# A two-layer hybrid decoder trunk on one core: the start rearranged, the S5 bursts spread, the LRU projection in three products

## The chip, the cores and the metric

The kernel runs on one core of a Trainium2 chip. Times are microseconds (us) of the whole program on the device; the figure compared is the median of several runs. The profile is one execution, with a record of each instruction.

## The reference, cut to what matters

Two pre-norm residual layers work on 256 tokens of width 1024, in fp32. Each layer normalises x, multiplies it by one wide input matrix, and feeds four token mixers: a gated linear recurrence (LRU), a diagonal state-space model (S5), retention, and sparse attention (NSA). Each mixer's output passes a SiLU gate and a branch projection; sigmoid weights merge the four, and one output projection is added to x.

```python
def hybrid_layer(x, norm_g, w_in, ...):
    h = rms_norm(x, norm_g)
    proj = jnp.einsum('bsd,de->bse', h, w_in)
    u_lru, u_s5, qkv_ret, q_nsa, kv_nsa, bg_nsa, gate_paths, merge = split_columns(proj, IN_SIZES)
    y_lru = rg_lru_mixer(u_lru, lru_conv_w, lru_conv_b, lru_wa, lru_ba, lru_wx, lru_bx, lru_lambda)
    y_s5 = s5_mixer(u_s5, s5_lambda_re, s5_lambda_im, s5_b_re, ..., s5_w_glu, s5_b_glu)
    ...
    ys = ys * jax.nn.silu(gate_paths.reshape(bsz, s, N_BRANCH, BRANCH_W))
    branch = jnp.einsum('bsnw,nwd->bsnd', ys, w_branch)
    merged = jnp.sum(jax.nn.sigmoid(merge.reshape(bsz, s, N_BRANCH, d)) * branch, axis=2)
    return x + jnp.einsum('bsd,de->bse', merged, w_out)
```

In the S5 mixer the states follow h[t] = a h[t-1] + B u[t] with complex a, and y = Re(C h) + D u.

## The kernel before, in words

**Chunks and units.** The weights come as 36 chunks (`CHUNKS`, L45), each of some 512 output columns, cut into units of two 128-row blocks (512 KB). A unit is numbered in the order of `UNITS`: u_s5 has units 0 to 3, cmp 4 to 7, u_lru 8 to 11, ret_v 12 to 15, nsa_kv 16 to 19, gate_s5 20 to 23, gate_lru 24 to 27. The chunks ck and cv are 2 MB each, have no units, and go into the buffers `merged` and `mt` (`load_cw1`, L583).

**Three products.** Most chunks are "split": ScalarE copies a unit of `raw` (4 buffers) to `w_hi` in a shorter fp32 format (`cast_units`, L711), VectorE or GpSimd subtracts to get the rest, `w_lo` (`split_lo`, L676 on GpSimd and L1274 on VectorE), and TensorE adds three products, hi*hi, hi*lo and lo*hi (`split_product`, L1692). Chunks in `NATIVE` (L72: cmp and u_lru) are multiplied as plain fp32 from `raw` and `h_full`; each such product stands as two instructions in the trace. `LO_ON_VECTOR` (L76) lists the chunks whose low halves VectorE makes; of the others GpSimd makes them.

**Queues.** Each engine runs its list in the order written. SyncE (SP) issues all weight loads: unit u is loaded when unit u-4 has been read, which is its low half for a split unit and TensorE's reading for a native one (L640). The two halves of `proj` in PSUM are used in turn by the chunks, so a chunk waits until the chunk two before it has been copied out (`evacuated`, L1709). For gate_s5 that means: until nsa_kv has been copied out.

**The S5 work.** For each half h of the channels VectorE builds input kernels (`make_w`), rotation angles (`angles`) and output kernels (`make_v`); ScalarE spreads them into block form (`spread_w`, `spread_v`), takes sines (`trig`) and copies out transposes (`keep_wT`, `keep_v0`). TensorE transposes (`turn_w`), computes the inputs of the states (`state_inputs`, 128 small matmuls), the kernels inside a stretch of four tokens (`chunk_kernels`, 32), and the outputs (`own_outputs`, 64, and `state_outputs`, 128). VectorE runs the recurrence (`scan_in`, `scan_steps`, `scan_out`). `angles(1)` comes after `scan_out(0)` since it writes over what that reads, and ScalarE's `trig(1)` waits for `angles(1)`. On ScalarE these lines follow one another, and the change leaves them as they are (L878 to L887):

```python
cast_units(UNIT_END[CHUNK["gate_s5"]])
trig(1)
act.wait_ge(chunk_done, ch("nsa_kv"))
...                                   # six copies out of nsa_kv, the last tells evac("nsa_kv")
spread_v(1)
```

**TensorE's order around the change** (L1898 to L1936): u_s5, turn_c, cmp, u_lru first half, turn_w(0,0), turn_w(0,1), transposes of cmp, u_lru second half, state_inputs(0), chunk_kernels(0), ret_v with turn_w(1,0) in its middle, turn_w(1,1), nsa_kv, state_inputs(1), own_outputs(0), state_outputs(0), ck, gate_s5 first half, chunk_kernels(1), hidden_T, gate_s5 second half, own_outputs(1), state_outputs(1), cv, gate_lru, merge_s5_0 and so on.

**The start.** ScalarE squares x with a sum, GpSimd takes the inverse root, VectorE scales an identity matrix by it (`scaled_identity`, L561), and TensorE multiplies x by that in plain fp32, which scales and turns x at once (`turn_x`, L566). ScalarE copies the result out twice, as `h_hi` and `h_full`, and VectorE subtracts them to get `h_lo` (L1167).

Of the kernel before, what the change touches and what calls it, by code (L numbers as in the profile page):

```python
# [16 lines left out]
P = 128  # L17
D = 1024
T = 256
# [52 lines left out]
NATIVE = ("cmp", "u_lru")  # L72
# [18 lines left out]
def vector_splits(upto):  # L91
# [14 lines left out]
    "dec_ready": 2, "diag_done": 2, "dt_exp": 1, "dt_rows": 1, "evacuated0": 16, "evacuated1": 16, "gate_tanh": 2,  # L106
    "h_done": 2, "hfull_done": 8, "hhi_done": 8, "hi_done": 100, "hidT_done": 2, "hid_arg": 1, "hid_ready": 1,
    "hid_tanh": 1, "hid_tm_ready": 2, "hlo_done": 8, "kcT_done": 1, "kcT_ready": 1, "kc_ready": 1, "kern_ready": 2,
    "kp_done": 2, "lam_abs": 1, "lam_exp": 1, "lo_done": 56, "lru_act": 16, "lru_m2": 1, "lru_mm": 1,
    "lru_sqrt": 1, "mT_done": 2, "mag_arg": 1, "mag_exp": 1, "mhi_done": 2, "mlo_done": 2, "mt_free": 6,  # L110
    "nT_done": 2, "nT_ready": 2, "nk_read": 1, "noT_done": 1, "no_cmp": 1, "nq_read": 1, "nrope_ready": 2,
    "out_token": 2, "qkT_done": 2, "qkT_ready": 2, "raw_loaded0": 448, "raw_loaded1": 448, "raw_loaded2": 448,
    "raw_loaded3": 448, "rnT_done": 1, "rn_ready": 1, "ro_done": 4, "rope_ready": 2, "rrstd": 1, "rs_done": 4,
    "rs_ready": 4, "rstd": 2, "rvar": 1, "sq": 4, "th_ready": 1, "th_sin": 3, "trig_done": 6, "u_ready": 1,
    "unit_used": 73, "v0_ready": 1, "v_ready": 2, "var": 2, "vbd_ready": 1, "vecT": 2, "vec_ready": 1,
    "vectors_loaded": 208, "vk_ready": 2, "vlo_done": 44, "wT_done": 4, "wT_ready": 4, "w_ready": 2,
    "wbd_ready": 2, "wl_loaded": 64, "xT_done": 4, "x_half": 3, "xc_ready": 1, "y_done": 2, "y_ready": 2,
    "yg_hi": 4, "yg_lo": 4, "yg_ready": 4, "yr_ready": 1, "z_arg": 1, "z_hi": 1, "z_lo": 1, "z_ready": 1,
    "z_tanh": 1}
# [62 lines left out]
def hybrid_trunk(nc, a, out):  # L182
# [4 lines left out]
    with ctx:  # L187
# [52 lines left out]
        diag = sb("diag", [P, TT, P])  # L240
# [129 lines left out]
        sq, var, rstd, diag_done = (sem(n) for n in ("sq", "var", "rstd", "diag_done"))  # L370
# [168 lines left out]
        def squares(half, t):  # L539

            e = slice(512 * half, 512 * half + 512)
            nc.scalar.activation(merged[:, t, e], x[:, t, e], ACT.Square,
                                 accum_out=st[:, 4 + 2 * half + t:5 + 2 * half + t]).then_inc(sq, 1)

        def mean_of_first_half(dve, l, link):

            Layer(dve, l).wait_ge(sq, TT if l else 2 * TT)
            link(nc.vector.tensor_scalar(st[:, 0:2], st[:, 4:6], 1.0 / D, EPS, ALU.mult, ALU.add))

# [11 lines left out]
        def scaled_identity(dve, l, t):  # L561

            Layer(dve, l).wait_ge(rstd, t + 1)
            nc.vector.tensor_scalar(diag[:, t, :], ident, st[:, 2 + t:3 + t], None, ALU.mult).then_inc(diag_done, 1)

        def turn_x(pe, l, t):  # L566

            Layer(pe, l).wait_ge(diag_done, t + 1)
            for k in range(KD):
                at = (k % 2) * T + t * P  # L570
# [6 lines left out]
        with nc.Block() as block:  # L577
            for l in range(DEPTH):
                @block.sync
                def _(queue):  # L580
# [15 lines left out]
                    if l == 0:  # L596
                        queue.dma_start(x[:, 0, :], a["x"][0][0:P, :]).then_inc(x_loaded[0], 16)
                        queue.dma_start(const[:, 0:P], a["constants"][:, 0:P]).then_inc(ident_loaded, 16)
                        queue.dma_start(x[:, 1, :], a["x"][0][P:T, :]).then_inc(x_loaded[1], 16)
                        sp.wait_ge(cleared, 1)  # L600
                        load_vectors(queue, 0, VECTORS_A)
                        prefetch(0)
                        prefetch(1)
                        queue.dma_start(const[:, P:N_CONST], a["constants"][:, P:N_CONST]).then_inc(const_loaded, 16)
                        prefetch(2)
                        prefetch(3)
# [10 lines left out]
                    cw1_at = {UNIT_END[CHUNK["ret_v"]] + 1: "ck", UNIT_END[CHUNK["gate_s5"]] + 2: "cv"}  # L617
# [36 lines left out]
                def _(pool):  # L654
# [7 lines left out]
                    if l == 0:  # L662
                        pool.memset(diag[:, 0, :], 0.0)
# [38 lines left out]
                def _(scalar):  # L702
# [54 lines left out]
                    if l == 0:  # L757
                        parameters(0)
                        cast_input(0, 0)
                        cast_input(0, 1)  # L760
                    for k in range(KD):
                        if k % 2 == 0:
                            act.wait_ge(xT_done, k // 2 + 1)
                        run(h_hi[:, k, :], M[:, k // 2, (k % 2) * T:(k % 2 + 1) * T], ACT.Copy, hhi_done,
                            scale=vec[:, V_NORM + k:V_NORM + k + 1])
                    if l == 0:
                        cast_input(0, 2)
                        cast_input(0, 3)
                    for k in range(KD):
                        run(h_full[:, k, :], M[:, k // 2, (k % 2) * T:(k % 2 + 1) * T], ACT.Copy, hfull_done,  # L770
                            scale=vec[:, V_NORM + k:V_NORM + k + 1])
                    def trig(h):
# [126 lines left out]
                    cast_units(UNIT_END[CHUNK["gate_s5"]] + 2)  # L899
                    hidden_turned(0, "ck")  # L900
# [49 lines left out]
                    gate_chunk("s5")  # L950
                    keep_y(1)
                    next_cast("cv")
                    hidden_rows(1, "cv")
                    hidden_turned(1, "cv")
# [108 lines left out]
                def _(vector):  # L1063
# [11 lines left out]
                    def parameters_a(s):  # L1075
# [6 lines left out]
                        v.tensor_scalar(S(11), lam_r, -1e-4, None, ALU.min)  # L1082
                        stage.wait_ge(dt_exp, 1)
# [64 lines left out]
                    if l == 0:  # L1148
                        mean_of_first_half(vector, 0, link)
                        for t in range(TT):  # L1150
                            mean_square(vector, 0, t)
                        expand_dt(vector, 0)
                        vector.wait_ge(ident_loaded, 16)
                        keep_vectors(vector, 0)
                        for t in range(TT):
                            scaled_identity(vector, 0, t)
                        parameters_a(0)
                        parameters_b(0)
                        vector.wait_ge(const_loaded, 16)
                        input_lo(0, 0)  # L1160
                        input_lo(0, 1)
                        parameters_c(0)
                    input_lo(l, 2)
                    input_lo(l, 3)
                    if l:
                        parameters_c(l)
                    for k in range(0, KD, 2):  # L1167
                        dve.wait_ge(hhi_done, k + 2)
                        dve.wait_ge(hfull_done, k + 2)
# [992 lines left out]
```

## Time and profile before

| | us |
|---|---|
| median of three runs (761.28 to 762.99) | 762.28 |
| the profiled execution | 762.22 |
| its span, first to last instruction | 760.4 |
| TensorE busy | 740.1 (97% of the span) |
| VectorE, ScalarE, GpSimd busy | 486.6, 418.8, 304.3 |

The span is cut from the first instruction to the last, so 1.8 us of the execution lie around it. Busy shares are means over all stages; matmuls overlap in the records, so the time that one takes is best read from the chain of waits, where a piece names a line, a count and a length.

### The profile page before, as it was taken

What the parts mean: (1) busy time and instruction counts of PE and PEld (TensorE: products, weight loads), DVE (VectorE), ACT (ScalarE), POOL (GpSimd) and SP (SyncE); (2) the same over time, 40 slices, a digit from 0 to 9 for tenths busy, and PEclk for the clock granted to TensorE, in tenths of its full rate; (3) what the DMA queues carried; (4) which work ended last, traced back from release to release, by engine and by line L of the source; (5) the groups of instructions that cost most, each with busy time, mean ns of one, the idle gap of its engine ahead of it and who ended that gap; (6) DMA issues with size and microseconds to landing.
All of it is one profiled execution on the core that took longest, in us unless ns stands there. A gap on an engine that the chain in (4) does not pass through costs nothing.

```text
span 760.4 us, 14637 instructions
## 1 busy us (share of the span) xinstructions
PE 740.1 (97%) x6046; PEld 630.6 (83%) x6046; DVE 486.6 (64%) x773; ACT 418.8 (55%) x673; POOL 304.3 (40%) x135
## 2 busy tenths in 40 slices
PE   7999899999999999999999998999999999999996
PEld 7888789889888888878898887888898788888785
DVE  4989977583679453534778898576564966153344
ACT  6686624546653656455458664354465546655441
POOL 3000000005778976788200000000555989766740
PEclk9999999999999999999999999999999999999999
DMA  8559464564355545555545775466635456545541
GB/s 257 149 168 283 157 224 145 176 235 139 92 157 166 169 140 166 169 164 167 147 97 167 254 189 191 144 217 194 193 98 152 136 149 186 164 135 175 170 135 55
DMA packets 87009, 126.85 MB, mean 167 GB/s; under 512 B 22072, under 2 KB 32672, under 8 KB 86944
## 3 DMA queue, kind: packets, MB, share of 16 engines
q1 hardware_dynamic: 86768, 125.89, 55.0%
q8 instruction: 47, 0.77, 0.4%
q14 instruction: 18, 0.15, 0.1%
q10 hardware_dynamic: 176, 0.04, 0.0%
HBM read 124.86 MB, written 1.05 MB: 166 GB/s over the span
## 4 chain that ended last, share of the span: by engine, by line
PE 85%; issue 7%; POOL 4%; DVE 1%; ACT 1%; ACTq 0%; POOLq 0%; DVEq 0%
PE proj L1695 62%; POOL w_lo L685 4%; PE M L1690 4%; PE proj L1732 4%; PE proj L1736 2%; PE M L2078 2%; PE proj L1763 2%; PE M L1883 1%; PE M L1894 1%; PE M L1851 1%; PE proj L1769 1%; PE proj L1785 1%; PE M L2052 1%; PE M L1955 1%; PE M L2047 1%
## 5 line engine op out<-in xcount | busy, mean ns | idle before, releaser
L685 POOL TENSOR_TENSOR w_lo<-raw,w_hi 128x1024 fp32r<-128x1024 f32 x112 | 287.9, 2601 | 408.4 <-ACT w_hi L707 385.3
L707 ACT ACTIVATE w_hi<-raw 128x1024 fp32r<-128x1024 f32 x200 | 206.5, 1054 | 111.9 <-PE proj L1695 64.7
L1695 PE MATMUL proj<-w_hi,h_hi 128*128 128x512 f32 x544 | 216.4, 398 | 1.5 <-POOL w_lo L685 1.5
L1695 PE MATMUL proj<-w_hi,h_lo 128*128 128x512 f32 x544 | 212.2, 390 | 0.0
L1695 PE MATMUL proj<-w_lo,h_hi 128*128 128x512 f32 x544 | 211.9, 389 | 0.0
L1695 PEld LDWEIGHTS proj<-w_hi,h_hi 128*128 128x128 f32 x544 | 102.2, 188 | 24.3 <-issue 2.7
L1695 PEld LDWEIGHTS proj<-w_hi,h_lo 128*128 128x128 f32 x544 | 102.1, 188 | 21.7
L1695 PEld LDWEIGHTS proj<-w_lo,h_hi 128*128 128x128 f32 x544 | 102.2, 188 | 20.4 <-issue 0.5
L1282 DVE TENSOR_TENSOR w_lo<-raw,w_hi 128x1024 fp32r<-128x1024 f32 x80 | 95.0, 1221 | 33.2 <-ACT w_hi L707 32.8
L1695 PE MATMUL proj<-w_hi,ys_hi 128*128 128x512 f32 x128 | 50.9, 397 | 0.5 <-POOL w_lo L685 0.5
L1695 PE MATMUL proj<-w_hi,ys_lo 128*128 128x512 f32 x128 | 50.0, 390 | 0.0
L1695 PE MATMUL proj<-w_lo,ys_hi 128*128 128x512 f32 x128 | 49.8, 389 | 0.0
L707 ACT ACTIVATE sc<-sc,st 128x256 f32<-128x256 f32 x64 | 28.2, 443 | 37.2 <-DVE st L1585 37.2
L1326 DVE SCALAR_TENSOR_TENSOR mt<-mt,proj 128x1024 f32<-128x1024 f32 x12 | 14.6, 1220 | 37.6 <-PE proj L1695 37.6
L1695 PE MATMUL proj<-h_hi,w_lo 128*128 128x256 f32 x128 | 36.2, 283 | 0.9 <-issue 0.9
L1695 PE MATMUL proj<-h_hi,w_hi 128*128 128x256 f32 x128 | 36.9, 288 | 0.0
L1695 PE MATMUL proj<-h_lo,w_hi 128*128 128x256 f32 x128 | 36.2, 283 | 0.0
L1695 PEld LDWEIGHTS proj<-w_hi,ys_hi 128*128 128x128 f32 x128 | 24.0, 188 | 6.0 <-issue 0.8
L1695 PEld LDWEIGHTS proj<-w_hi,ys_lo 128*128 128x128 f32 x128 | 24.0, 188 | 5.2
L1732 PE MATMUL proj<-h_full,raw 128*128 128x256 f32 x128 | 28.3, 379 | 0.0
L1695 PEld LDWEIGHTS proj<-w_lo,ys_hi 128*128 128x128 f32 x128 | 24.1, 188 | 4.7
L1732 PEld LDWEIGHTS proj<-h_full,raw 128*128 128x128 f32 x128 | 24.2, 190 | 3.3
(335 smaller groups left out, 1200.5 us busy)
## 6 DMA issues: line engine op xcount, KB each, us to landing
raw<-in_w_in SPq DMA_DIRECT2D x152, 512.0 KB, 4.2
raw<-in_w_branch SPq DMA_DIRECT2D x32, 512.0 KB, 3.9
raw<-in_w_out SPq DMA_DIRECT2D x16, 512.0 KB, 4.6
raw<-in_s_w_glu SPq DMA_DIRECT2D x8, 512.0 KB, 4.8
raw<-in_w_in SPq DMA_DIRECT2D x8, 256.0 KB, 3.1
merged<-in_nsa_ck_w SPq DMA_DIRECT2D x4, 512.0 KB, 7.1
mt<-in_nsa_ck_w SPq DMA_DIRECT2D x4, 512.0 KB, 9.0
merged<-in_nsa_cv_w SPq DMA_DIRECT2D x4, 512.0 KB, 4.5
```

Of the source, the lines that this page charges most:

```text
L685: nc.gpsimd.tensor_tensor(w_lo[:, slot(s, l), 0:n * w], raw[:, u % N_RAW, 0:n * w], w_hi[:, slot(s, l), 0:n * w].bitcast(f32), ALU.subtrac ...
L707: i = nc.scalar.activation(out_, in_, func, **kw)
L1282: v.tensor_tensor(w_lo[:, slot(s, l), 0:w], raw[:, u % N_RAW, 0:w], w_hi[:, slot(s, l), 0:w].bitcast(f32), ALU.subtract).then_inc(vlo_done, 1)
L1326: v.scalar_tensor_tensor(m, m, 1.0, src, ALU.add, ALU.mult).then_inc(evac(full), 1)
L1690: return nc.tensor.transpose(dst, src, ident[0:rows_, 0:rows_])
L1695: last = mm(dst, left[i], right[j], start=start and n == 0, stop=stop and n == 2, skip_group_check=True)
L1732: last = mm(ps[:, m * T:(m + 1) * T], rw[:, m * P:(m + 1) * P], h_full[:, k, :], start=st_ and m % 2 == 0, stop=sp_, skip_group_check=True)
L1736: last = mm(ps[:, 512 * t:512 * t + w], h_full[:, k, t * P:(t + 1) * P], rw, start=st_, stop=sp_, skip_group_check=True)
L1763: mm(ps[:, m * T:(m + 1) * T], w[:, slot(k // 2, l), e], h_hi[:, k, :], start=k == 0 and m % 2 == 0 and w is w_hi, stop=False, skip_group_ ...
L1769: last = mm(ps[:, m * T:(m + 1) * T], w_hi[:, slot(k // 2, l), e], h_lo[:, k, :], start=False, stop=k == KD - 1, skip_group_check=True)
L1785: last = mm(pr(name)[j:j + 32, 0:256], flat(nqT[:, :, :])[:, (16 * m + k) * 32:(16 * m + k + 1) * 32], cw1(k // 4)[:, (k % 4) * 256:(k % 4 ...
L2078: last = mm(M[j:j + 32, 3, at + g * HD:at + (g + 1) * HD], probT[:, block, j:j + 32], nv[:, key, i, :], start=first, stop=final)
```

## The change

- u_lru leaves `NATIVE`: ScalarE casts its four units, GpSimd makes their low halves, and TensorE does three products a block.
- `turn_x` turns a scaled copy of x with transposes; VectorE makes the copy (`scaled_x`, into `merged`) for half a row block at a time. The squares go to `h_full` as scratch.
- `h_lo` is computed out of PSUM by VectorE; `h_full` is copied out behind it.
- In layer 0, raw unit 0 is loaded before the small vectors and the rest of the constants after unit 3; ScalarE puts the casts of the first units between the copies of `h_hi`, and the parameter functions of ScalarE and VectorE (`parameters`, `parameters_e`, `parameters_b`, `parameters_c`) behind them.
- The S5 steps on TensorE, ScalarE and VectorE are reordered. The softplus chain of the LRU (L1365 to L1378) moves behind the low halves of gate_lru. The loads of ck move five units later.

```diff
-NATIVE = ("cmp", "u_lru")
+NATIVE = ("cmp",)
...
+        def scaled_x(dve, l, t):
             Layer(dve, l).wait_ge(rstd, t + 1)
-            nc.vector.tensor_scalar(diag[:, t, :], ident, st[:, 2 + t:3 + t], None, ALU.mult).then_inc(diag_done, 1)
+            for half in range(2):
+                e = slice(512 * half, 512 * half + 512)
+                nc.vector.tensor_scalar(merged[:, t, e], x[:, t, e], st[:, 2 + t:3 + t], None, ALU.mult).then_inc(x_scaled, 1)
...
-                last = nc.tensor.matmul(M[:, k // 2, at:at + P], x[:, t, k * P:(k + 1) * P], diag[:, t, :], start=True, stop=True)
+                last = nc.tensor.transpose(M[:, k // 2, at:at + P], merged[:, t, k * P:(k + 1) * P], ident)
...
-                    cw1_at = {UNIT_END[CHUNK["ret_v"]] + 1: "ck", UNIT_END[CHUNK["gate_s5"]] + 2: "cv"}
+                    cw1_at = {UNIT_END[CHUNK["nsa_kv"]] + 2: "ck", UNIT_END[CHUNK["gate_s5"]] + 2: "cv"}
...
ScalarE:
+                        if l == 0 and k in (0, 4, 6):
+                            cast_input(0, max(0, k // 2 - 1))
...
+                    cast_units(UNIT_END[CHUNK["cmp"]] + 1)
                     run(u_s5[:, :, :].rearrange("p q (j c) -> p q j c", j=LC),
                         pr("u_s5")[:, :].rearrange("p (q c j) -> p q j c", q=KB, j=LC), ACT.Copy, evac("u_s5"))
-                    spread_w(0)
-                    keep_v0()
-                    trig(0)
+                    cast_units(UNIT_END[CHUNK["cmp"]] + 2)
                     act.wait_ge(chunk_done, ch("cmp"))
...
-                    keep_wT(0, 0)
-                    keep_wT(0, 1)
+                    cast_units(UNIT_END[CHUNK["u_lru"]])
+                    spread_w(0)
                     act.wait_ge(cmpT_done, 1)
...
+                    keep_v0()
                     cast_units(UNIT_END[CHUNK["u_lru"]] + 1)
+                    trig(0)
+                    keep_wT(0, 0)
+                    keep_wT(0, 1)
+                    cast_units(UNIT_END[CHUNK["u_lru"]] + 2)
                     spread_v(0)
...
VectorE:
+                    for k in range(KD):
+                        if k % 2 == 0:
+                            dve.wait_ge(hhi_done, k + 2)
+                        v.scalar_tensor_tensor(h_lo[:, k, :], M[:, k // 2, (k % 2) * T:(k % 2 + 1) * T],
+                                               vec[:, V_NORM + k:V_NORM + k + 1], h_hi[:, k, :].bitcast(f32),
+                                               ALU.mult, ALU.subtract).then_inc(hlo_done, 1)
...
+                    split_lo("ret_v", 0)
                     dve.wait_ge(v0_ready, 1)
                     make_v(0)
+                    split_lo("ret_v", 1)
+                    scan_in(0)
+                    split_lo("ret_v", 2)
...
+                    split_lo("ret_v", 3)
+                    keep_kernels(0)
+                    split_lo("nsa_kv", 0, 1)
                     make_v(1)
+                    split_lo("nsa_kv", 2, 3)
+                    scan_steps(0)
+                    scan_out(0)
+                    split_lo("gate_s5", 0, 1)
+                    angles(1)
+                    split_lo("gate_s5", 2)
+                    scan_in(1)
+                    split_lo("gate_s5", 3)
+                    scan_steps(1)
+                    scan_out(1)
+                    keep_kernels(1)
+                    conv()
+                    split_lo("gate_lru", 0, 1, 2, 3)
...
TensorE:
                     chunk("u_lru", 1)
+                    turn_w(0, 0)
+                    turn_w(0, 1)
+                    chunk("ret_v", range(0, 1))
                     state_inputs(0)
+                    chunk("ret_v", range(1, 2))
                     chunk_kernels(0)
-                    pe.wait_ge(hlo_done, KD)
-                    chunk("ret_v", 0)
+                    chunk("ret_v", range(2, 4))
                     turn_w(1, 0)
-                    chunk("ret_v", 1)
+                    chunk("nsa_kv", range(0, 1))
                     turn_w(1, 1)
-                    chunk("nsa_kv")
+                    chunk("nsa_kv", range(1, 2))
                     state_inputs(1)
+                    chunk("nsa_kv", 1)
                     own_outputs(0)
                     state_outputs(0)
+                    chunk("gate_s5", 0)
                     compress(0, "ck")
-                    chunk("gate_s5", 0)
                     chunk_kernels(1)
+                    chunk("gate_s5", 1)
                     hidden_T(0, "ck")
-                    chunk("gate_s5", 1)
                     own_outputs(1)
                     state_outputs(1)
+                    chunk("gate_lru", 0)
                     compress(1, "cv")
-                    chunk("gate_lru", 0)
+                    chunk("gate_lru", range(2, 3))
                     hidden_T(1, "cv")
-                    chunk("gate_lru", 1)
+                    chunk("gate_lru", range(3, 4))
```

## Rows read from the trace of the kernel before

**Rows 1.** Two groups of part 5: count, busy, mean ns of one, idle before, releaser.

```profile
L685 POOL TENSOR_TENSOR w_lo<-raw,w_hi 128x1024 fp32r<-128x1024 f32 x112 | 287.9, 2601 | 408.4 <-ACT w_hi L707 385.3
...
L1282 DVE TENSOR_TENSOR w_lo<-raw,w_hi 128x1024 fp32r<-128x1024 f32 x80 | 95.0, 1221 | 33.2 <-ACT w_hi L707 32.8
```

**Rows 2.** Stretches: length, busy of PE, PEld, DVE, ACT, POOL, clock, DMA.

```profile
12.00:16.00 4.00, 3.79 (x23) 3.62 (x23) 2.50 (x8) 3.96 (x9) 0.00 (x0) 0.70 0.98 260
...
60.00:80.00 20.00, 19.98 (x114) 16.13 (x116) 19.22 (x28) 10.64 (x12) 0.00 (x0) 1.00 0.89 259
```

**Rows 3.** Chain of waits, layer 0 to nsa_kv: start, length, what.

```profile
24.58 3.84 PE proj L1769 x32
28.42 0.87 PE M L1690 x8
...
36.84 6.91 PE proj L1732 x32
...
52.84 1.92 PE M L1851 x128
54.77 0.87 PE M L1865 x32
...
62.20 5.46 PE proj L1695 x24
```

**Rows 4.** Chain of waits, the S5 outputs, and three places of layer 1.

```profile
85.94 2.25 issue
...
90.56 5.95 PE proj L1695 x48
...
103.90 2.31 PE M L1883 x64
...
384.15 3.81 PE M L571 x32
...
457.62 2.29 issue
```

**Rows 5.** Timeline of VectorE, layer 0: start, length, line, operation.

```profile
39.67 2.50 DVE L1178 TENSOR_TENSOR mt<-sc,powers 128x512 f32<-128x512 f32 x4 [0.63 <-ACT sc L707]
...
43.42 2.49 DVE L1178 TENSOR_TENSOR merged<-sc,powers 128x512 f32<-128x512 f32 x4
...
54.94 0.69 DVE L1231 TENSOR_TENSOR sc<-M,sc 128x512 f32<-128x512 f32 x1 [0.67 <-PE M L1851]
...
62.25 0.35 DVE L1291 COPY s5x<-M 128x192 f32<-128x192 f32 x1
...
79.76 0.43 DVE L1219 TENSOR_SCALAR sc<-sc 128x512 f32<-128x512 f32 x1
```

**Rows 6.** Timeline of ScalarE, layer 0.

```profile
13.26 1.99 ACT L707 ACTIVATE w_hi<-raw 128x1024 fp32r<-128x1024 f32 x2
15.15 3.00 ACT L707 ACTIVATE h_hi<-M,vec 128x256 fp32r<-128x256 f32 x8
...
80.81 1.14 ACT L707 ACTIVATE sc<-sc 128x512 f32<-128x512 f32 x2
...
84.54 0.41 ACT L707 ACTIVATE nv<-proj 128x256 f32<-128x256 f32 x1
...
103.52 1.06 ACT L707 ACTIVATE w_hi<-raw 128x1024 fp32r<-128x1024 f32 x1 [0.21 <-DMA raw<-in_w_in]
104.48 1.01 ACT L707 ACTIVATE gate<-proj 128x1024 f32<-128x1024 f32 x1
```

**Rows 7.** VectorE while GpSimd subtracts: two sources in SBUF, then one in PSUM.

```profile
191.22 3.32 DVE L1482 SCALAR_TENSOR_TENSOR sc<-sc 128x1024 f32<-128x1024 f32 x1
...
226.31 1.21 DVE L1324 SCALAR_TENSOR_TENSOR merged<-mt,proj 128x1024 f32<-128x1024 f32 x1
```

**Rows 8.** Loads of raw units between 28 and 45 us, one line's view.

```profile
DMA to landing us min/median/max: 3.4/3.7/4.7
```

**Rows 9.** Timeline of TensorE: turning x in layer 0.

```profile
10.06 5.47 PE L571 MATMUL M<-diag,x 128*128 128x128 f32 x32 [0.85 <-DVE diag L564]
```

More of the change, by code:

```diff
@@ L121 @@
+    "xT_done": 4, "x_half": 3, "x_scaled": 4, "xc_ready": 1, "y_done": 2, "y_ready": 2, "yg_hi": 4, "yg_lo": 4,
+    "yg_ready": 4, "yr_ready": 1, "z_arg": 1, "z_hi": 1, "z_lo": 1, "z_ready": 1, "z_tanh": 1}
 TWO_PI = 2.0 * math.pi
@@ L1082, in parameters_a, with parameters_e @@
                         v.tensor_scalar(S(11), lam_r, -1e-4, None, ALU.min)
+                    def parameters_e(s):
+                        stage = Layer(vector, s)
                         stage.wait_ge(dt_exp, 1)
@@ L1378, in _ @@
                     link(v.tensor_scalar(S(4)[:, 4:8], q_, 0.5 * 8.0, None, ALU.mult))
-                    split_lo("ret_v", 0, 1)
-                    scan_in(0)
-                    split_lo("ret_v", 2)
-                    dve.wait_ge(evac("cmp"), ev("cmp"))
-                    v.memset(blocks[:, :, :, NCMP:16], 0.0)
-                    for m in range(2):
-                        for r8 in range(2):
-                            src = x2[:, m].rearrange("p h (n r) -> p r h n", r=8)[:, :, :, r8:r8 + NCMP]
-                            at = 16 * m + 8 * r8
-                            i = v.tensor_tensor(blocks[:, at:at + 8, :, 0:NCMP], src,
-                                                bc(pos[:, m, 8 * r8:8 * r8 + 8].unsqueeze(2).unsqueeze(3), [P, 8, 2, NCMP]), ALU.add)
-                    i.then_inc(blk_ready, 1)
-                    v.tensor_scalar(bgate[:, :, :], bgate[:, :, :], 1.0, 0.5, ALU.add, ALU.mult)
-                    split_lo("ret_v", 3)
-                    keep_kernels(0)
-                    scan_steps(0)
-                    split_lo("nsa_kv", 0, 1)
-                    scan_out(0)
-                    split_lo("nsa_kv", 2, 3)
-                    angles(1)
-                    split_lo("gate_s5", 0, 1)
-                    scan_in(1)
-                    split_lo("gate_s5", 2)
-                    scan_steps(1)
-                    split_lo("gate_s5", 3)
-                    scan_out(1)
-                    keep_kernels(1)
-                    conv()
-                    split_lo("gate_lru", 0, 1, 2, 3)
                     dve.wait_ge(y_done, 2)
@@ L1729, in chunk @@
                                     rw = raw[:, u % N_RAW, kk * w:(kk + 1) * w]
-                                    if name == "u_lru":
-                                        for m in range(4):
-                                            last = mm(ps[:, m * T:(m + 1) * T], rw[:, m * P:(m + 1) * P], h_full[:, k, :],
-                                                      start=st_ and m % 2 == 0, stop=sp_, skip_group_check=True)
-                                    else:
-                                        for t in range(TT):
-                                            last = mm(ps[:, 512 * t:512 * t + w], h_full[:, k, t * P:(t + 1) * P], rw,
-                                                      start=st_, stop=sp_, skip_group_check=True)
-                                elif name in ("gate_s5", "gate_lru"):
+                                    for t in range(TT):
+                                        last = mm(ps[:, 512 * t:512 * t + w], h_full[:, k, t * P:(t + 1) * P], rw,
+                                                  start=st_, stop=sp_, skip_group_check=True)
+                                elif name in ("u_lru", "gate_s5", "gate_lru"):
                                     for m in range(4):
@@ L1814, in _ @@
                         for n in range(18):
-                            mm(proj[1][:, 0:P], diag[:, 0, :], diag[:, 0, :], start=True, stop=True)
+                            mm(proj[1][:, 0:P], blank[:, :], blank[:, :], start=True, stop=True)
                         tensor.wait_ge(ident_loaded, 16)
+                        turn_x(tensor, 0, 0)
                         turn_vectors(tensor, 0)
-                        for t in range(TT):
-                            turn_x(tensor, 0, t)
+                        turn_x(tensor, 0, 1)
                     input_chunk()
@@ L1902, in _ @@
                     chunk("u_lru", 0)
-                    turn_w(0, 0)
-                    turn_w(0, 1)
                     pe.wait_ge(cmp_read, 2)
```

111 lines of the change are left out of this document (58 added, 53 removed).

## The prediction, made before the change was run

> **What bounds the kernel now.** I read the busy times first, then the chain of waits, then the timelines of the three other engines around the S5 work, then stretches with the granted clock. TensorE is busy 97% of the span, and the chain of waits is nearly all matmuls that follow one another: the pieces of [rows 3] stand end to end, whichever chunk they belong to. So work taken from TensorE counts in full, and so does every wait put on it. The exceptions are two long pieces called "issue", one in each layer, of 2.25 and 2.29 us, in the S5 outputs [rows 4]. They stand where 320 small matmuls follow one another (inputs of the second half, own outputs, state outputs). The other fact that decides is VectorE. Between 60 and 80 us it works for 19.22 of 20 us [rows 2]: it is off the chain, but has nearly nothing to spare in just the stretch that the change reorders.
>
> The sum is made against the profiled execution: span 760.4 and 1.8 around it, 762.2 in all, the median of the runs within 0.1.
>
> **The beginning (A).** Turning x takes 5.47 us in layer 0 [rows 9] and 3.81 in layer 1 [rows 4] for the same 32 records. Eight plain turns take 0.87 [rows 3], so 16 take 1.75. Layer 0 saves 5.47 - 1.75 = 3.7, less one scaled half block ahead of the first turn (a VectorE operation of that shape: 0.43, [rows 5]) and a few tenths for the casts of 1.0 that now stand between the copies of h_hi [rows 6]: -3.1. In layer 1 the most is 2.1; the second row block waits for its root and two halves of 0.43 behind it, so I take -0.8 (between 0 and -2.1). Both: **-3.9**. The loads' new order and the parameter functions lie beside the 11 us of u_s5 that follow.
>
> **u_lru in three products (B).** Before: two halves of 6.91 [rows 3], 13.8. After: 96 products of the kind of gate_s5, whose 48 take 5.95 [rows 4], so 11.9: -1.9. Against that stands a new wait. Its first unit is loaded when the first of cmp has been read, a quarter into cmp, which takes 36.84 - (28.42 + 0.87) = 7.55 [rows 3], so 1.9 in. Then come 3.7 of load [rows 8], 1.0 of cast [rows 6] and 2.6 of GpSimd [rows 1]: 9.2, against 7.55, a wait of 1.7. Later units come every 3.0 and take GpSimd 2.6. Net -0.2 a layer, **-0.4** (between -3.8, no wait, and +2).
>
> **GpSimd beside VectorE (C).** The trace shows two prices for a VectorE operation while GpSimd subtracts. With one source in PSUM it takes 1.21; with both sources in SBUF it takes 3.32 [rows 7], where such an operation of VectorE alone takes 1.22 [rows 1]. The four low halves of u_lru are the first work of that kind on GpSimd beside VectorE's S5 kernels, and these have both sources in SBUF. In layer 0 VectorE has some 18 us of it between h_lo and the first low half of ret_v; stretched by the four subtractions (4 x 2.4) it gets there at about 52.9, where TensorE would be ready at 49.0: **+4.0** (0 by the row with PSUM, 6 if the stretch is worse). In layer 1, where VectorE begins these steps earlier, I count about 10 us to spare and take 0.
> The Trainium skill ("SBUF — State Buffer", section "Who interferes with whom") says that a VectorE instruction with two SBUF inputs contends with a GpSimd instruction that reads SBUF, and that the one which comes second blocks. The slow row above agrees; by the rule the four operations go one after the other, and the sum has the same +4.0.
>
> **The wait at gate_s5 (E).** This is the largest term. gate_s5 starts in the half of proj that nsa_kv leaves, and ScalarE copies nsa_kv out only behind trig(1), which waits for angles(1) on VectorE. Count from the end of state_inputs(0) on both sides.
> VectorE before: from 54.94 to the end of angles(1) at 80.19, 25.25 us with 0.5 idle [rows 5]. The change puts into this stretch make_v(1), 43.42 - 39.67 = 3.75 as its twin [rows 5], and two more low halves, 2.3 [rows 1]: 30.8. ScalarE's trig(1) and the six copies then take from 80.81 to 84.95, 4.1 [rows 6]: 34.9.
> TensorE after, in the same stretch, by [rows 3]: one unit of ret_v 2.73, kernels 0.87, two units 5.46, turn_w 0.87, one unit of nsa_kv 2.73, turn_w 0.87, one unit 2.73, state_inputs(1) 1.92, two units 5.46, own outputs 2.31 [rows 4], state outputs 1.92 (128 small ones, as state_inputs): 27.9.
> So TensorE waits 34.9 - 27.9 = 7.0 in each layer. On top, VectorE itself now stalls ahead of make_v(1): it is through keep_kernels(0) 7.7 after its start (62.60 - 54.94, [rows 5]), and 8.7 with the low half of nsa_kv's first unit, but the second unit's cast stands on ScalarE behind keep_wT(1,0), which needs turn_w(1,0), on TensorE 2.73 + 0.87 + 5.46 + 0.87 = 9.9 in, and then a copy and a cast of about 1 each: 12.4. That is 3.7 more, 10.7 a layer: **+21.4** (14 without the stall, 0 in the first rival). Queued behind the waiting trig(1) are the copies of nsa_kv, spread_v(1) and all later casts; TensorE's whole list waits for them. The ck loads, five units later, are no longer ahead of the units of gate_s5's beginning, but two of its casts stand ahead of trig(1) and behind these 2 MB on SP's queue; I reckon them to land 2.7 before angles(1) ends, so they cost nothing here (a rival below).
>
> **The clock (F).** In the stretch 12 to 16 the granted clock is 0.70 of full speed [rows 2], after TensorE had stood idle at the start; that turning of x cost 5.47 - 3.81 = 1.7 more than in layer 1. After an idle of some 10 us I expect the same fall from 2.4 to 1.2 GHz: 2 x 1.7 = **+3.4** (0 to 6).
>
> **The wait at gate_lru (G).** gate_lru waits for gate_s5 to be copied out, and ScalarE does that behind casts of units that SP loads behind cv, which goes into ck's place once ck is done. Before, from ck's end at 90.56 [rows 4] to the end of that copy at 105.49 [rows 6]: 14.9. TensorE now has only 11.6 between (kernels(1) 0.87, half of gate_s5 5.95, hidden_T some 0.5, an estimate of this sum alone, own outputs 2.31, state outputs 1.92), since the first half of gate_s5 went ahead of ck: 3.3 a layer, **+6.6** (0 to 8).
>
> **The bursts (H).** 320 small matmuls in a row become 128 and 192 with a half chunk between. The two long "issue" pieces go: **-4.5** (0 to -4.5).
> The Trainium skill ("Runtime: NRT & Kernel Launch", section "Instruction fetch mechanics") says that crossing a block of 256 instructions is mostly hidden. By that the spreading would gain nothing, and the total would be 4.5 higher; the two pieces speak against it.
>
> The softplus chain and the remaining moves lie beside TensorE's work on engines that are not awaited there: 0.
>
> Sum: -3.9 - 0.4 + 4.0 + 21.4 + 3.4 + 6.6 - 4.5 = +26.6. From it I take 0.6 for what terms C and G share with waits next to them: 762.2 + 26 = **788**.
>
> **Rivals.**
> - *Slower, but only by the floor.* VectorE has no stall ahead of make_v(1), GpSimd costs it nothing, the clock stays: -3.9 - 0.4 + 14.0 + 6.6 - 4.5 = +11.8, 774. For it: the loads of nsa_kv come earlier now that ck is behind them. Against: the cast is late by ScalarE's order, not by its load.
> - *The ck loads decide.* The two casts ahead of trig(1) wait for units behind 2 MB of ck, and that goes past angles(1) by 3 a layer: 794. For it: ScalarE already waits for loads at 103.5 behind such a transfer [rows 6]. Against: my count has 2.7 to spare.
> - *Faster: the copy of nsa_kv is in time.* One mechanism: VectorE, without its waits, reaches angles(1) early enough that trig(1) and the copies end before state_outputs(0). It decides once the chain from state_inputs(0) falls from 34.9 below 27.9; then neither E, F nor G arises, and with C at nothing only -3.9, -0.4, -4.5 and some smaller gaps in the bursts (about 2) remain: 751. For it: angles(1) needs only scan_out(0). Against: VectorE's idle time there was 0.5 of 25 us, so 7 us have no source.
>
> **How the numbers follow.** The forecast has 0.62, the floor 0.22, the ck loads 0.08, the faster case 0.08. The forecast's own range is 778 to 796 (C at 0, clock at 0, up to their upper bounds). The range that holds the time 8 times in 10 runs from 770, below the floor's 774, to 797. About 0.2%, 1.5 us, is what a measurement can tell from no change here: faster 0.08, within it 0.02, slower 0.90.
>
> **What would show it.** In the chain of waits of the changed kernel: a piece of ScalarE's copies of nsa_kv, released by VectorE's angles, ahead of gate_s5 in each layer, with TensorE idle for 7 to 11 us between the state outputs and gate_s5 and a clock below 1.0 behind it; about 3 us idle at gate_lru, released by ScalarE's copy to gate; about 4 at ret_v in layer 0, with VectorE operations of 3 us beside GpSimd's low halves at 33 to 45 us; no "issue" piece over 2 us; u_s5 done at about 25. The prediction is wrong if the copies of nsa_kv end before the state outputs do.

## The result, and the profile after

The changed kernel takes 790.5 us, the kernel before 762.9 in the same comparison: a ratio of 1.0364, 95% interval 1.035 to 1.0379. It is slower by 27.6 us, where +26 (788) was forecast. The profiled execution of the changed kernel has a span of 787.3 against 760.4, 26.9 more, and its account follows. The boundaries are starts on TensorE's timeline; layer 1 is counted from the last product of layer 0.

| Stretch of TensorE | before, layer 0 | after, layer 0 | layer 0 | layer 1 |
|---|---|---|---|---|
| start to the end of u_s5 | to 28.26 | to 26.62 | -1.6 | -0.6 |
| turn_c to behind u_lru and its 16 turns | to 52.77 | to 52.60 | +1.5 | -0.4 |
| state_inputs(0) to ahead of ck and gate_s5 | to 88.56 | to 97.19 | +8.8 | +11.4 |
| to the end of hidden_T of cv | to 116.71 | to 132.55 | +4.3 | +3.5 |
| sum | | | +13.0 | +13.9 |

(In the last row of after, the unit of gate_lru that now lies ahead of hidden_T, 2.9 us, is taken off.) So 20.2 of the 26.9 us arise between state_inputs(0) and gate_s5, where the prediction put its largest term.

The first view is TensorE's list of waits in the changed kernel: what waited, for which engine and tile, the total, how often, the longest.

```profile
PE proj L1714 <- ACT nv L715: 15.5, 2, 8.0
PE proj L1714 <- POOL w_lo L693: 6.1, 6, 2.2
PE M L1908 <- issue: 5.0, 3, 2.1
...
PE proj L1714 <- ACT gate L715: 3.2, 1, 3.2
PE proj L1777 <- DVE w_lo L1161: 2.0, 1, 2.0
```

The top line is the predicted one: matmuls into proj wait twice, 15.5 us together, for ScalarE's copy into nv, the last copy of nsa_kv. The fourth is the predicted wait at gate_lru, but once instead of twice. The third is new to the prediction: the "issue" pieces of [rows 4], which the change was to take away, are still there: 5.0 us in all, of 5.8 in the same list of the kernel before.

The chain of waits of layer 0 says why nv is late (start, length, what):

```profile
91.80 0.70 DVE sc L1235
92.53 0.44 DVE sc L1236
92.98 1.16 ACT sc L715 x2
...
96.31 0.55 ACT kd L715 x2
97.19 8.67 PE proj L1714 x48
...
118.91 2.09 issue
```

VectorE's angles(1) ends with the line L1236 at 92.97, where it was 80.19 before [rows 5]; at once ScalarE takes the sines and copies nsa_kv, and TensorE begins gate_s5. Its half chunk then takes 8.67, where it was 5.95 [rows 4].

The stall of VectorE ahead of make_v(1), from its timeline (in brackets the idle before, and who ended it), and ScalarE's last cast and its sines, from its own:

```profile
70.98 1.23 DVE L1299 TENSOR_TENSOR w_lo<-raw,w_hi 128x1024 fp32r<-128x1024 f32 x1 [4.28 <-ACT w_hi L715]
72.12 2.49 DVE L1195 TENSOR_TENSOR merged<-sc,powers 128x512 f32<-128x512 f32 x4
```

```profile
89.01 1.06 ACT L715 ACTIVATE w_hi<-raw 128x1024 fp32r<-128x1024 f32 x1 [1.00 <-DMA raw<-in_w_in]
92.98 1.15 ACT L715 ACTIVATE sc<-sc 128x512 f32<-128x512 f32 x2 [2.92 <-DVE sc L1236]
```

The stall is 4.28, forecast 3.7. The last cast behind the ck loads ends 2.9 before angles(1), forecast 2.7: the rival of the ck loads is out.

Three stretches of the changed kernel: length, busy time of PE, PEld, VectorE, ScalarE and GpSimd, granted clock, DMA share.

```profile
38.00:42.00 4.00, 4.00 (x24) 4.00 (x23) 3.93 (x3) 3.62 (x7) 4.00 (x2) 0.57 0.78 219
...
97.00:102.00 5.00, 4.81 (x22) 4.81 (x23) 4.93 (x7) 3.50 (x8) 0.00 (x0) 0.50 0.00 0
102.00:106.00 4.00, 4.00 (x32) 3.81 (x34) 3.93 (x6) 0.00 (x0) 0.00 (x0) 0.84 0.01 2
```

After the wait at gate_s5 the clock is 0.50, that is 1.2 GHz, for 5 us. The first line is one that was not forecast: the clock fell behind the wait of 2.2 us for the first low half of u_lru too.

Layer 1 has the wait at gate_lru (chain of waits; SPq is SyncE issuing a load):

```profile
494.00 0.51 SPq L455
494.55 8.45 DMA raw<-in_w_in
503.05 0.94 issue
503.98 1.01 ACT gate L715
505.04 7.49 PE proj L1714 x48
```

A unit of raw, queued behind cv's 2 MB, lands 8.45 us after its issue. The 0.94 us called "issue" behind it is ScalarE's cast of that unit, which its timeline has at 503.02; then comes the copy to gate, and TensorE starts gate_lru 3.2 late and again at half clock (7.49). In layer 0 the same copy ends at 121.2, but there the "issue" piece of 2.09 inside the state outputs had already held TensorE until 121.4: one wait hid the other.

### The profile page after: what moved, and what is told of

The parts are those of the page before. It is cut to its first block, busy times and chain, and to the rows that moved or that the text cites. A ratio compares the mean times of both kernels' runs of the same rounds, so it can differ in the third digit from the quotient of the medians.

```text
span 787.3 us, 14738 instructions
## 1 busy us (share of the span) xinstructions
PE 742.1 (94%) x6078; PEld 632.3 (80%) x6078; DVE 507.5 (64%) x786; ACT 425.7 (54%) x681; POOL 326.1 (41%) x143
## 4 chain that ended last, share of the span: by engine, by line
PE 64%; issue 12%; DVE 12%; ACT 5%; POOL 4%; DMA 2%; SPq 1%; POOLq 0%; DVEq 0%; ACTq 0%
PE proj L1714 54%; POOL w_lo L693 4%; PE M L1709 3%; DVE w_lo L1299 2%; DMA raw<-in_w_in 2%; ACT sc L715 2%; PE M L2095 2%; ACT w_hi L715 1%; PE proj L1799 1%; PE M L2069 1%; PE M L1972 1%; DVE merged L1195 1%; PE M L2064 1%; DVE sc L1231 1%; DMA rows<-in_s_d 1%
## 5 line engine op out<-in xcount | busy, mean ns | idle before, releaser
L693 POOL TENSOR_TENSOR w_lo<-raw,w_hi 128x1024 fp32r<-128x1024 f32 x120 | 309.6, 2610 | 413.3 <-ACT w_hi L715 390.1
L715 ACT ACTIVATE w_hi<-raw 128x1024 fp32r<-128x1024 f32 x208 | 214.5, 1054 | 128.1 <-DMA raw<-in_w_in 66.0
L1714 PE MATMUL proj<-h_hi,w_hi 128*128 128x256 f32 x192 | 59.4, 309 | 22.8 <-ACT nv L715 15.5
L1714 PEld LDWEIGHTS proj<-h_hi,w_hi 128*128 128x128 f32 x192 | 40.8, 212 | 25.5 <-ACT nv L715 15.9
L1714 PE MATMUL proj<-h_hi,w_lo 128*128 128x256 f32 x192 | 58.0, 302 | 0.0
L1714 PE MATMUL proj<-h_lo,w_hi 128*128 128x256 f32 x192 | 58.0, 302 | 0.0
L1714 PEld LDWEIGHTS proj<-h_lo,w_hi 128*128 128x128 f32 x192 | 40.6, 211 | 0.0
L1714 PEld LDWEIGHTS proj<-h_hi,w_lo 128*128 128x128 f32 x192 | 40.6, 211 | 0.0
```

The lines of the kernel that those rows point to most:

```text
L693: nc.gpsimd.tensor_tensor(w_lo[:, slot(s, l), 0:n * w], raw[:, u % N_RAW, 0:n * w], w_hi[:, slot(s, l), 0:n * w].bitcast(f32), ALU.subtrac ...
L715: i = nc.scalar.activation(out_, in_, func, **kw)
L1714: last = mm(dst, left[i], right[j], start=start and n == 0, stop=stop and n == 2, skip_group_check=True)
```

## The experiments

Each time is a median of several runs; those of the kernel before beside them were 762.4 to 763.3. In the diffs a line of "..." stands for lines left out.

**The cause of the wait at gate_s5.** The copies first:

```diff
-                    cast_units(UNIT_END[CHUNK["gate_s5"]])
-                    trig(1)
+                    cast_units(UNIT_END[CHUNK["gate_s5"]] - 2)
                     act.wait_ge(chunk_done, ch("nsa_kv"))
...
+                    cast_units(UNIT_END[CHUNK["gate_s5"]])
+                    trig(1)
                     spread_v(1)
```

> The changed kernel, with ScalarE's six copies of nsa_kv ahead of the last two casts of gate_s5 and of trig(1). Theory (the wait at gate_s5 comes from these copies standing behind trig(1), which waits for angles(1)): the idle of 8.2 and 7.8 us ahead of gate_s5 goes, and with it the half clock in the first half of gate_s5 (8.6 and 8.3 us go to 5.9). Next late is then chunk_kernels(1), whose spread_v(1) still stands behind trig(1): about 3 us a layer come back there, and the wait at gate_lru in layer 1 goes. 773 us (769 to 778). Rival 1 (the low halves or loads of gate_s5 are late anyway): TensorE waits at gate_s5 for w_lo instead, 785 or more. Rival 2 (the idle belongs to something else): 790.

Measured 777.5 (776.9 to 777.9), 13 less than the changed kernel instead of 17. TensorE's waits:

```profile
PE proj L1715 <- DVE w_lo L1300: 7.9, 5, 3.3
...
PE M L1898 <- DVE s5x L1309: 3.1, 2, 1.6
...
PE M L1880 <- issue: 1.8, 2, 0.9
```

The wait for nv is gone from the list, and gate_s5 takes 5.95 again. New are the waits for VectorE: at gate_lru for its first low half (3.3 us, and half clock behind it) and at own_outputs(1) for the kernels (1.6). The third line is a smaller wait at chunk_kernels(1), as expected there: ScalarE's last copy of spread_v(1), behind trig(1), ends at 98.21, and TensorE starts at 98.31. The theory holds for the place. The 4 us that it missed say more: VectorE itself is behind, and whatever TensorE needs from it next is late.

**VectorE's own chain.** make_v(1) into the stall:

```diff
-                    split_lo("nsa_kv", 0, 1)
+                    split_lo("nsa_kv", 0)
                     make_v(1)
+                    split_lo("nsa_kv", 1)
```

> The changed kernel, with make_v(1) moved ahead of the second low half of nsa_kv on VectorE, so that it fills the 4.3 us in which VectorE waits there for a cast. Theory (VectorE's own chain up to angles(1) sets the start of gate_s5): angles(1) ends 3.7 to 4.3 earlier, the idle ahead of gate_s5 falls to about 4 in each layer: 782 us if the clock still falls behind it, 777 if it doesn't. Rival 1 (the casts behind the ck loads decide once VectorE is earlier): 787 to 789. Rival 2 (VectorE's stall was hidden): 790.

Measured 782.2 (781.2 to 784.6), as expected. From VectorE's timeline and TensorE's waits:

```profile
71.31 3.50 DVE L1299 TENSOR_TENSOR w_lo<-raw,w_hi 128x1024 fp32r<-128x1024 f32 x3 [0.58 <-ACT w_hi L715]
```

```profile
PE proj L1715 <- ACT nv L715: 11.3, 2, 6.3
```

The stall falls from 4.28 to 0.58, the wait for nv from 15.5 to 11.3. Together with the first experiment this settles the term: VectorE's list up to angles(1), stall included, sets when gate_s5 starts.

**The clock behind the wait.** Something for TensorE to do in the idle:

```diff
                     state_outputs(0)
+                    pe.wait_ge(evacuated[1], CHUNK["ck"] // 2)
+                    for n in range(8):
+                        mm(pr("ck")[:, 0:512], ident, flat(h_full[:, 0:2, :]), start=True, stop=True)
                     chunk("gate_s5", 0)
```

> The changed kernel, with 8 plain fp32 matmuls (no result used) on TensorE between the state outputs and gate_s5, which fill some 7 of its 8 us of idle. Theory (the first half of gate_s5 takes 8.6 and 8.4 us instead of 5.9 because the clock falls in the idle): the wait stays, the half chunk takes 5.9 again, -5: 785.5 us (784.5 to 787). Rival 1 (the half chunk is slow for another reason): 790 or more.

Measured 786.5 (783.1 to 789.1). The same stretch as above, in this run:

```profile
97.00:102.00 5.00, 4.96 (x41) 4.96 (x42) 4.93 (x7) 3.36 (x7) 0.00 (x0) 1.00 0.01 2
```

The half chunk begins at 97.04, as before, and takes 5.95 and 5.94 in the two layers instead of 8.60 and 8.30: the clock was the whole of that difference, 5.0 us in all. The time fell by 4.0. In the profiled run (789.07, the slowest of the four) the gain of layer 0 is lost again at gate_lru: TensorE, now earlier, waits 1.06 there for the copy to gate, behind a stall of 2.29, and half of gate_lru takes 8.61 at a clock of 0.50, where the changed kernel's took 5.94.

**The wait at gate_lru.** The copy of gate_s5 ahead of the casts:

```diff
-                    gate_chunk("s5")
+                    act.wait_ge(chunk_done, ch("gate_s5"))
+                    run(flat(gate[:, 0]), pr("gate_s5")[:, :], ACT.Silu, evac("gate_s5"))
+                    cast_units(UNIT_END[CHUNK["gate_s5"]] + 4)
                     hidden_turned(0, "ck")
```

> The changed kernel, with ScalarE's copy of gate_s5 ahead of the casts of units 24 to 27, of which the last two wait for loads behind cv. Theory (that wait sets the start of gate_lru): the 3.4 us idle ahead of gate_lru in layer 1 goes, and the half clock behind it (7.4 us instead of 5.9 for half of gate_lru); in layer 0 the 2.3 us inside the state outputs hid the wait, so nothing changes there: 785.5 us (784 to 787). Rival 1 (the late casts of gate_lru's own units take the place): 788 or more. Rival 2 (TensorE waited for something else): 790.

Measured 787.7 (785.2 to 789.3), so -2.8 of the -5 expected. The wait of layer 1 is gone, but the half of gate_lru has a stall in it there (chain of waits):

```profile
502.67 0.55 PE proj L1716 x3
503.22 1.46 issue
504.68 5.65 PE proj L1716 x45
```

Layer 0 did change, against the expectation: behind a stall of 2.21 in the state outputs half of gate_lru ran at half clock (0.54 from 121 to 124) and took 7.43 instead of 5.94.

**u_lru, and GpSimd beside VectorE.** Here only u_lru is plain fp32 again:

```diff
-NATIVE = ("cmp",)
+NATIVE = ("cmp", "u_lru")
...
```

> The changed kernel with u_lru multiplied as plain fp32 again, so that GpSimd makes no low halves there; all else as changed. Theory (in the changed kernel the three products save about 2 us a layer in matmuls, and give it back in the wait for the first low half and, in layer 0, at half clock behind it; GpSimd's hold on VectorE is covered): 789 us (787 to 791), and the VectorE operations of 2.5 to 3.1 us at 35 to 46 us shrink to their 0.4 to 1.1 without TensorE gaining from it. Rival 1 (the hold on VectorE costs TensorE the 4.0 of the prediction's term C): 785. Rival 2 (the three products do gain): 793.

Measured 787.1 (786.3 to 788.2), 3.4 less than the changed kernel and at the lower end of what was expected. VectorE's timeline of the changed kernel, and then of this one:

```profile
35.04 3.12 DVE L1231 TENSOR_TENSOR sc<-const,small 128x512 f32<-128x512 f32 x1
...
40.94 2.49 DVE L1233 TENSOR_SCALAR sc<-sc 128x512 f32<-128x512 f32 x1
...
49.80 0.55 DVE L1207 TENSOR_TENSOR ret_v<-merged 128x384 f32<-128x384 f32 x1
```

```profile
34.64 1.09 DVE L1231 TENSOR_TENSOR sc<-const,small 128x512 f32<-128x512 f32 x1
...
36.49 0.43 DVE L1233 TENSOR_SCALAR sc<-sc 128x512 f32<-128x512 f32 x1
...
41.22 0.55 DVE L1207 TENSOR_TENSOR ret_v<-merged 128x384 f32<-128x384 f32 x1
46.44 1.22 DVE L1299 TENSOR_TENSOR w_lo<-raw,w_hi 128x1024 fp32r<-128x1024 f32 x1 [4.67 <-ACT w_hi L715]
```

Four operations that take 0.4 to 1.1 take 2.5 to 3.1 beside GpSimd, and the same point of VectorE's list comes at 49.80 instead of 41.22. TensorE doesn't notice in either kernel: it starts ret_v at 52.6 and 50.6, without a wait for VectorE. VectorE without the hold idles 4.67 us instead. From ret_v to gate_s5 it takes 44.6 in the changed kernel and 44.4 here, so the hold costs nothing further on either. Of the 2.0 at ret_v, 1.6 arise behind u_s5, by the wait and the clock of the three products. The two profiled executions lie only 0.9 apart (789.12, the lowest of its five, and 788.21, the highest of its four), so where the rest of the 3.4 between the medians arises is not shown.

**The beginning alone**, on the kernel before (all of the change but u_lru, the order of the S5 steps, the softplus chain and the place of ck's loads):

> The kernel before with the new beginning alone (x scaled and turned plainly, h_lo out of PSUM, loads and casts of the start in their new order); u_lru as plain fp32, the order of the S5 steps as before. Theory (the beginning gains by its fewer turning instructions and loses part of it to a fall of the clock in layer 0): 1.6 in layer 0 and 0.6 in layer 1, 760.5 us (759.5 to 761.5). Rival 1 (the full 3.9 of the prediction's term A): 759. Rival 2 (the parameter functions, now later, make TensorE wait further on): 763 or more.

Measured 757.7 (756.8 to 759.8), ratio 0.9932 (0.9905 to 0.9959): faster than both kernels, and by more than expected. u_s5 ends at 25.21, 3.05 earlier, just term A's estimate for layer 0. TensorE stood idle for 1.98 us ahead of it both here and in the changed kernel; here the granted clock stayed at 1.00 and the first pass took 8.26, with a short wait for the second low half in it, and there it fell to 0.50 and the pass took 9.27, where layer 1's takes 7.75. So the fall cost about 1.5 there and nothing here. And the list of waits had a second part:

```profile
PE M L1909 <- issue: 2.8, 1, 2.8
```

The "issue" pieces of layer 1 [rows 4] are not in it, though the order of the S5 steps was not changed.

**What the "issue" pieces are.** In the trace of before, two of TensorE's 47 fetches of instructions (16 KB each) begin at 85.70 and 457.54. The two longest gaps from the start of one matmul to the start of the next run from 85.72 to 88.19, in the state outputs, and from 457.24 to 459.91, nine matmuls into ck, so not in the S5 outputs, where the prediction has both, but right behind them. Two tests on the kernel before: shift the list, and split the burst. Stalls are given as such gaps between starts from here on.

```diff
+                        for n in range(48):
+                            mm(proj[1][0:32, 0:32], diag[:, 0, 0:32], diag[:, 0, 0:32], start=True, stop=True)
                         tensor.wait_ge(ident_loaded, 16)
```

> The kernel before, with 48 more tiny matmuls behind the warm-up matmuls of the start, where TensorE stands idle for some 2 us; nothing else. They only shift where TensorE's later instructions fall in its list. Theory (the long pieces called issue are stalls of TensorE's instruction supply: the trace shows a fetch of 16 KB at each of them, and they fall into a burst of small matmuls or not by the place of the burst in the list; this count gives layer 1 about the place that it had in the run of the new beginning alone, which showed none there): the 2.7 and 1.1 us of layer 1 go or change by over 1 us, the 2.5 of layer 0 changes too: 759 us (757 to 761), though no work was taken away. Rival 1 (the pieces come from data or engines near them): both stay, 762 to 764.

Measured 762.5 (760.4 to 764.5). The time that I expected missed: the 48 tiny matmuls (96 records) took 3.2 and put the turning of x off from 10.06 to 12.55, and layer 0 got stalls of 2.8 and 1.9 for its 2.5 and 0.6. But layer 1 is the clean test, the same work with the list 48 matmuls further on (chain of waits):

```profile
460.63 1.95 PE M L1896 x125
462.58 0.04 PE proj L1785
462.63 1.73 PE proj L1785 x31
464.36 5.95 PE proj L1695 x48
```

Here stood 2.29 of "issue" [rows 4]. The stall of 0.9 in gate_s5 is gone too. VectorE's and ScalarE's work around this place lies mostly 5.5 to 5.9 later than in the kernel before, and TensorE's burst 5.6, so their places beside one another hardly moved. The rival would have the stall stay; it doesn't.

```diff
-                    chunk("nsa_kv")
+                    chunk("nsa_kv", 0)
                     state_inputs(1)
+                    chunk("nsa_kv", 1)
```

> The kernel before, with state_inputs(1) put between the two halves of nsa_kv on TensorE, so that 320 small matmuls in a row become 128 and 192; nothing else. Theory of the prediction's term H (the spreading takes the long issue pieces away): -2.5 in layer 0 and -2.7 in layer 1, 757.5 us. Rival 1 (where the place in the list decides, 192 in a row can still stall): one of them stays in part, 759 to 761. Rival 2 (state_inputs(1) now waits for the rotation copies in front of it): 763 or more.

Measured 760.2 (759.4 to 762.7): layer 0's gap halves to 1.2, layer 1 keeps its 2.8, so the first rival was nearer. A burst of 192 still stalls; the prediction's term H fails by this. So shorter ones:

```diff
-                    chunk("nsa_kv")
+                    chunk("nsa_kv", 0)
                     state_inputs(1)
+                    chunk("nsa_kv", range(2, 3))
                     own_outputs(0)
+                    chunk("nsa_kv", range(3, 4))
                     state_outputs(0)
...
-                    chunk("gate_s5", 1)
+                    chunk("gate_s5", range(2, 3))
                     own_outputs(1)
+                    chunk("gate_s5", range(3, 4))
                     state_outputs(1)
```

> The kernel before, with TensorE's order of c_units alone: state_inputs(1), own and state outputs of the first half each between units of nsa_kv, own and state outputs of the second half between units of gate_s5; no more than 128 small matmuls in a row. Theory (the stalls come from the instruction supply and go where the bursts are short): the gaps of 2.5, 0.6, 2.7 and 1.1 us of the kernel before go, some 6.5 in all: 756 us (755 to 757.5). Rival 1 (c_units gained by the earlier start instead): 760 or more. Rival 2 (copies of nsa_kv later, a new wait): 762.

Measured 755.8 (755.5 to 756.8), ratio 0.9911 (0.9894 to 0.9929), as expected: 7 us from an order of TensorE's list alone. Its list of waits has no line with "issue" at all; it begins

```profile
PE proj L1695 <- POOL w_lo L685: 2.0, 4, 0.7
PE M L571 <- DVE diag L564: 1.9, 2, 1.1
```

**A version that beats both.** The beginning, two moves at the start, and the softplus chain where the change has it:

```diff
ScalarE:
+                    if l == 0:
+                        cast_input(0, 0)
                     act.wait_ge(vec_ready, 1)
                     for k in range(KD):
-                        if l == 0 and k in (0, 4, 6):
+                        if l == 0 and k in (4, 6):
VectorE:
+                        input_lo(0, 0)
                         parameters_a(0)
-                        input_lo(0, 0)
...
```

> The kernel before with the new beginning, and three small things more: ScalarE's first cast of layer 0 ahead of its wait for the turned vectors, VectorE's first low half ahead of the first parameter operations, and the softplus chain of the LRU behind the low halves of gate_lru, as the change has it. Theory (the start in layer 0 waits for the first cast and low half, and VectorE, 3 us short there, makes TensorE wait at ret_v and nsa_kv): -0.8 at the start, -2 at these waits, against the run of the new beginning alone (757.7): 755 us (753 to 757). Rival (instruction stalls take it back, since TensorE comes to its bursts at another time): 757 to 758.

Measured 755.4 (754.4 to 756.9). The idle ahead of u_s5 falls from 1.98 to 0.71, VectorE's late low halves at ret_v and nsa_kv go from the list of waits, and a stall of 3.28 in the state outputs of layer 0 remains. With the burst in two:

> As c_start, and state_inputs(1) between the two halves of nsa_kv. Theory (192 small matmuls in a row stall less than 320): the 3.0 us stall of layer 0 falls to about 1, 753.5 us (752 to 755). Rival (where a fetch falls decides, and the place in the list is unchanged up to there): no gain on c_start.

Measured 755.4 (752.9 to 756.8): the stall is 2.42 instead of 3.28, and the median doesn't move; the rival was nearer. With the order of b_units:

> As c_burst, and each group of small matmuls of S5 with a unit of large ones on both sides: own and state outputs of a half apart, by a unit of nsa_kv or of gate_s5. No more than 128 small ones stand in a row. Theory (a burst of 128 with 2.7 us of large ones ahead leaves time for each fetch): no stall over 0.6 us in the S5 work, 753 us (751 to 755). Rival (the copies of nsa_kv and of gate_s5 come later, as these chunks end later): a new wait ahead of ck or gate_s5, 757 or more.

Measured 751.7 (751.2 to 752.2), ratio 0.9857 (0.9834 to 0.9879): 11 us faster than the kernel before, 39 faster than the changed one. Chain of waits, layer 0:

```profile
72.07 2.95 PE proj L1711 x12
75.02 2.31 PE M L1899 x64
77.33 2.96 PE proj L1711 x12
80.29 1.93 PE M L1910 x128
82.21 1.73 PE proj L1801 x32
83.94 5.94 PE proj L1711 x48
```

Work stands against work, with nothing between. The runs of this kernel and of b_units also lie within 1.3 us of one another, those of c_burst within 4.

## Why the prediction was right, and which of its steps were not

The direction, the place and the total held: 790.5 for 788, within the range, by a wait at gate_s5 that comes from VectorE. The steps, one by one:

- **E, the wait at gate_s5 (+21.4).** Right in mechanism, shown by both experiments on it; 15.5 us of waiting for nv, and 20.2 for the whole stretch. The wait itself is smaller than forecast by what TensorE lost ahead of it: 27.9 us were reckoned for it from state_inputs(0), and it took 31.6 in layer 0, by a stall of 1.5 in its small matmuls, shorter waits for low halves and kernels, and units that took some 2.9 instead of 2.73. Those lie in front of a wait and cost nothing. The other side was sized well: nv came after 39.7, forecast 38.6.
- **C, GpSimd's hold on VectorE (+4.0).** Failed. The hold is there and even larger on VectorE (8.6 us), but TensorE was at ret_v at 52.6, not at 49.0, and VectorE's low half for it was done at 51.5, forecast 52.9: the step took TensorE's arrival from terms A and B, and these were too good by 3.6. What a hold costs is decided by who waits for the held engine. The Trainium skill's rule on two SBUF inputs ("SBUF — State Buffer", section "Who interferes with whom") agrees with the row of L1231, 3.12 for 1.09.
- **B, u_lru (-0.4).** Mis-sized: +1.1. The wait for the first low half was 2.2 and 1.9 where 1.7 was reckoned, and the fall of the clock behind it (1.4 in layer 0, none in layer 1) was not in the sum.
- **A, the beginning (-3.9).** Mis-sized in the changed kernel: -2.2, as an idle of 1.98 ahead of u_s5, for the first cast and low half, cost its clock. Alone it gave the 3.05 of layer 0 in full.
- **F, the clock (+3.4).** Right in mechanism, 5.0 at gate_s5, and the same fall after three shorter waits besides (1.5 at u_s5, 1.4 at u_lru, 1.5 at gate_lru), which no term had.
- **G, the wait at gate_lru (+6.6).** Right in layer 1 (3.2, and 1.5 of clock), nothing in layer 0, where a stall lay over it.
- **H, the bursts (-4.5).** Failed. 5.0 us of "issue" remain in the changed kernel's state outputs, so the list of waits has 0.8 less of it and not 4.5. Where the stalls fall goes with the place in the list (p_phase); 192 small matmuls in a row can still have one (b_burst), and with 128 between units of large ones none is left (b_units, c_units). The Trainium skill ("Runtime: NRT & Kernel Launch", section "Instruction fetch mechanics") calls a block's crossing mostly hidden: beside large matmuls it is, and in these bursts it is not, by 7 us in this kernel.

Added up, E's wait (-5.9), C (-4.0) and G's wait (-3.4) came out 13.3 below the forecast. A (+1.7), B (+1.5), the clock at gate_s5 and gate_lru (+3.1) and, as the rest, H with what TensorE lost ahead of the waits (+7.3) came out 13.6 above it. E and that rest belong together, as time lost ahead of a wait shortens the wait. That C and G on one side and A, B and the clock on the other cancelled was luck: the mechanism was foreseen, the closeness of the total was not earned. The range has a slip of its own: C and the clock at 0 give 788 - 4.0 - 3.4 = 780.6 for its lower end, and it says 778.

## What to carry to other kernels

When a step is moved on one engine, add up the whole list of the engine that feeds it, from a common event to the release, and set it against the new list of the engine that waits: the difference of those two sums was the result here. An engine off the chain that is busy 19 of 20 us is a bound in waiting. Where a chain shows "issue" inside runs of tiny instructions, split the runs with large ones before doing anything cleverer.

## What the runs showed of the hardware

- Stalls called "issue", of up to 3.3 us between starts, stand in or right behind bursts of 192 to 320 small matmuls. The two longest of the kernel before lie at a fetch of TensorE's instructions; they move or go when the list is shifted, and are absent with S5 bursts of at most 128 between units of large matmuls. That the fetch is their cause is the reading that these runs support; no run changed the fetch itself.
- An idle of 1.98 us ahead of u_s5 and one of 2.2 ahead of u_lru were followed by half clock in layer 0 of the changed kernel (9.27 for a pass that takes 7.75 in layer 1, 7.30 for a half that takes 5.84 there). The same 1.98 in the run of the beginning alone, and 1.85 ahead of u_lru in layer 1, were not. Each idle of 7.6 and 8.0 ahead of gate_s5 was.
- GpSimd's subtraction held VectorE also in an operation with a single source in SBUF: 2.49 for 0.43.
